# A two-layer hybrid decoder trunk: gate units between the latent units, a third kept column block, alternating merge banks, and a three-matmul MoE scatter

### What does this kernel compute?

```python
def rmsnorm(x, gain):
    xf = x.astype(jnp.float32)
    y = xf * lax.rsqrt(jnp.mean(xf * xf, axis=-1, keepdims=True) + NORM_EPS)
    return (y * gain.astype(jnp.float32)).astype(x.dtype)

def moe_swiglu(h, w_router, w_gate, w_up, w_down):
    logits = (h @ w_router).astype(jnp.float32)
    top_val, top_idx = lax.top_k(logits, TOP_K)          # TOP_K = 2 of N_EXPERTS = 8
    top_w = jax.nn.softmax(top_val, axis=-1)
    combine = jnp.sum(jax.nn.one_hot(top_idx, N_EXPERTS, dtype=jnp.float32) * top_w[..., None], axis=-2)
    y = jnp.zeros_like(h)
    for e in range(N_EXPERTS):
        y = y + combine[..., e:e + 1] * swiglu(h, w_gate[e], w_up[e], w_down[e])
    return y

def reference(x, p, positions, ...):                     # x (1, 512, 1024), DEPTH = 2
    for i in range(DEPTH):
        h = rmsnorm(x, mix_norm[i])
        proj = h @ w_in[i]
        (fq, fk, fv, fz, dq, dk, dv, cq, ckv, kr, gates) = jnp.split(proj, split_at, axis=-1)
        o_fox = causal_block_attention(...)              # 6 heads x 64
        o_dil = dilated_attention(...)                   # 6 heads x 64
        q_c = to_heads(rmsnorm(cq, mla_q_norm[i]) @ w_uq[i], MLA_HEADS)      # cq, ckv: 256 wide
        q_c = jnp.concatenate([q_c[..., :64], rope(q_c[..., 64:], positions)], axis=-1)
        kv_c = to_heads(rmsnorm(ckv, mla_kv_norm[i]) @ w_ukv[i], MLA_HEADS)
        ...
        o_mla = causal_block_attention(q_c, k_c, kv_c[..., 64:], mla_scale)  # 4 heads
        g_fox, g_dil, g_mla = jnp.split(jax.nn.sigmoid(gates), N_BRANCHES, axis=-1)
        merged = (g_fox * (from_heads(o_fox) @ w_br_fox[i])
                  + g_dil * (from_heads(o_dil) @ w_br_dil[i])
                  + g_mla * (from_heads(o_mla) @ w_br_mla[i]))
        x = x + merged @ w_out[i]
        h = rmsnorm(x, ffn_norm[i])
        if i % 2 == 0:
            x = x + swiglu(h, w_ffn_gate[j], w_ffn_up[j], w_ffn_down[j])     # D_FF 2816
        else:
            x = x + moe_swiglu(h, ...)                                       # D_FF_EXPERT 1408
        g = jax.nn.sigmoid(rmsnorm(x, ple_norm[i]) @ w_ple_gate[i])
        x = x + g * (p[i] @ w_ple_proj[i])
    return rmsnorm(x, final_norm)
```

### What was edited?

- Latent stage: the four latent units alternate between banks 3 and 7; two kept gate units (KEPT_EARLY) are run behind them during the dilated attention, and the normalised ckv gets its own tiles (ck_hi, ck_lo) and is normalised ahead of the query heads. The dilated attention's plan has 66 steps instead of 50, the latent attention's 56 instead of 48.
- Merge: three column blocks are kept instead of two, so the loop has 5 turns; their branch products alternate between banks 0 to 2 and 3 to 5, and the sigmoids of the kept gates are taken in place, one block ahead.
- MoE: the scatter of a block is three matmuls with 128 rows instead of two with 128 rows and two with 32. The third has the high parts of slots 128 to 159 in rows 0 to 31, their low parts in rows 32 to 63, and zeros below. The slot weights are made by matmuls of 160 columns, and VectorE applies them to the down product as it leaves PSUM, no longer after the turn. The scatter runs one f earlier.

```diff
-KEPT = 2
+KEPT, KEPT_EARLY = 3, 2
...
-LATENT_STEPS = 6 * KC + 2
-KEPT_STEPS = 3 * KEPT * KC
+LATENT_STEPS = (6 + KEPT_EARLY) * KC + 2
+KEPT_STEPS = (3 * KEPT - KEPT_EARLY) * KC
-DIL_PLAN = ((9, 0, 1, 1, 1), (6, 0, 1, 1, 1), (5, 0, 1, 1, 1), (5, 0, 1, 1, 1), (5, 0, 1, 1, 1), (2, 0, 1, 1, 1))
-MLA_PLAN = ((10, 1, 2, 2, 1), (6, 1, 2, 2, 1), (5, 1, 2, 2, 1), (3, 1, 2, 2, 1))
+DIL_PLAN = ((11, 1, 2, 1, 1), (6, 1, 2, 1, 1), (6, 1, 2, 1, 1), (6, 1, 2, 1, 1), (5, 1, 2, 1, 1), (2, 1, 2, 1, 1))
+MLA_PLAN = ((12, 1, 2, 2, 1), (8, 1, 2, 2, 1), (7, 1, 2, 2, 1), (5, 1, 2, 2, 1))
...
-        kept = at("kept", [P, 3 * KEPT, T], F32, at2 + 5120)
+        kept_at = (at0 + 61440, at0 + 63488, at0 + 59392) + tuple(at2 + 5120 + 2048 * n for n in range(6))
+        kept = [at(f"kept{n}", [P, T], F32, kept_at[n]) for n in range(3 * KEPT)]
...
-                load(rows(a["w_uq"][l], 2), 2, MLA_HEADS * QK_M)
-                load(rows(a["w_ukv"][l], 2), 2, MLA_HEADS * P)
-                for m in range(KC - KEPT, KC):
-                    for b in range(3):
-                        load(cols(w_in, KC, C_GATES + b * D + m * P), KC, P)
+                for n in range(3 * KEPT):
+                    if n == KEPT_EARLY:
+                        load(rows(a["w_uq"][l], 2), 2, MLA_HEADS * QK_M)
+                        load(rows(a["w_ukv"][l], 2), 2, MLA_HEADS * P)
+                    load(cols(w_in, KC, C_GATES + n % 3 * D + (KC - KEPT + n // 3) * P), KC, P)
...
-                if i < 32:
+                if i < (4 + KEPT_EARLY) * KC:
                     u, k = divmod(i, KC)
                     if k == 0:
                         if u == 1:
                             pe.wait_ge(rope_ready, t.rope_ready.now())
-                        elif u == 2:
-                            pe.wait_ge(raw_ready, t.raw_ready.next(2))
-                            pe.wait_ge(sq_ready, t.sq_ready.now() + 2)
-                        elif u == 3:
+                        elif u in (2, 3):
+                            pe.wait_ge(raw_ready, t.raw_ready.next())
+                            pe.wait_ge(sq_ready, t.sq_ready.now() + u - 1)
+                        elif u >= 4:
                             pe.wait_ge(root_ready, t.root_ready.next())
                         unit_of[0] = next_unit()
-                    bank = (3, 7, 7, 3)[u]
-                    last = product(ps[:, bank, :], unit_of[0], [(k * P, k)], h_hi, h_lo, first=(k == 0), last=(k == KC - 1))
+                    last = product(ps[:, FILL_BANKS[u % 2], :], unit_of[0], [(k * P, k)], h_hi, h_lo, first=(k == 0), last=(k == KC - 1))
                     if k == KC - 1:
                         last.then_inc(unit_done, t.unit_done.inc())
-                    if i == 19:
-                        norm_sums(2, 3)
-                elif i < 48:
-                    part, j = divmod(i - 32, KC)
+                    if i in (27, 35):
+                        pe.wait_ge(raw_ready, t.raw_ready.next())
+                        norm_sums(2, 3 if i == 27 else 7)
+                elif i < (6 + KEPT_EARLY) * KC:
+                    part, j = divmod(i - (4 + KEPT_EARLY) * KC, KC)
                     hd, k = divmod(j, 2)
                     if j == 0:
-                        if part == 0:
-                            pe.wait_ge(raw_ready, t.raw_ready.next(2))
-                            pe.wait_ge(sq_ready, t.sq_ready.now() + 2)
                         pe.wait_ge(hlo_ready, t.hlo_ready.next(2))
                         unit_of[0] = next_unit()
                     if k == 0:
-                        if part == 0 and hd == 1:
-                            pe.wait_ge(root_ready, t.root_ready.next())
-                        elif part == 0 and hd >= 2 or part == 1 and hd < 2:
+                        if part == 0 and hd < 2:
+                            pe.wait_ge(gate_kept, t.gate_kept.next())
+                        elif part == 0 or hd < 2:
                             pe.wait_ge(rope_ready, t.rope_ready.now())
-                        elif part == 1:
+                        else:
                             pe.wait_ge(v_ready, t.v_ready.now())
                     n = P if part else QK_M
-                    last = product(ps[0:n, FILL_BANKS[hd % 2], :], unit_of[0], [(k * MLA_HEADS * n + hd * n, k)], cn_hi, cn_lo, first=(k == 0), last=(k == 1))
+                    last = product(ps[0:n, FILL_BANKS[hd % 2], :], unit_of[0], [(k * MLA_HEADS * n + hd * n, k)],
+                                   ck_hi if part else cn_hi, ck_lo if part else cn_lo, first=(k == 0), last=(k == 1))
                     if k == 1:
                         if hd < MLA_HEADS - 1:
                             last.then_inc(head_done, t.head_done.inc())
                         else:
                             last.then_inc(unit_done, t.unit_done.inc())
-                if i == 33:
-                    norm_sums(2, 7)
-                if i in (35, 37, 39, 41):
-                    latent_rotated((i - 35) // 2)
-                if i in (43, 45, 48, 49):
-                    latent_turned((43, 45, 48, 49).index(i))
+                if i in (51, 53, 55, 57):
+                    latent_rotated((i - 51) // 2)
+                if i in (59, 61, 64, 65):
+                    latent_turned((59, 61, 64, 65).index(i))
...
-                def branches():
+                def branches(bank0):
                     s = next_unit()
-                    pe.wait_ge(mlo_ready, t.mlo_ready.now())
                     for b, (c0, c1) in enumerate(((0, 3), (3, 6), (6, 8))):
-                        last = product(ps[:, 3 + b, :], s, [(c * P, c) for c in range(c0, c1)], o_hi, o_lo)
+                        last = product(ps[:, bank0 + b, :], s, [(c * P, c) for c in range(c0, c1)], o_hi, o_lo)
                     last.then_inc(unit_done, t.unit_done.inc())
                     t.mlo_ready.add()
 
                         product(ps[:, b, :], next_unit(), block_cols(KC), h_hi, h_lo).then_inc(unit_done, t.unit_done.inc())
                         t.sig_ready.add()
                     pe.wait_ge(olo_ready, t.olo_ready.now())
-                    branches()
+                    pe.wait_ge(mlo_ready, t.mlo_ready.now())
+                    branches(3)
+                pe.wait_ge(sig_ready, t.sig_ready.now())
                 for m in range(KEPT):
-                    branches()
-                    t.sig_ready.add(3)
+                    if m:
+                        pe.wait_ge(mlo_ready, t.mlo_ready.now(back=1))
+                    branches(m % 2 * 3)
+                t.sig_ready.add(3 * KEPT)
...
-                    for tile, (j0, _) in enumerate(SLOT_TILES):
-                        pe.wait_ge(y32_ready, t.y32_ready.now(back=1))
-                        for k in range(KC // 2):
-                            last = nc.tensor.transpose(ps[:, 6 + tile, k * P:(k + 1) * P],
-                                                       y_t[:, half * (KC // 2) + k, j0:j0 + P], ident)
-                        last.then_inc(y_turned, t.y_turned.inc())
-                        t.y32_ready.add()
+                    pe.wait_ge(ylo_ready, t.ylo_ready.now())
+                    for k in range(KC // 2):
+                        last = nc.tensor.transpose(ps[:, 6, k * P:(k + 1) * P], y_t[:, half * (KC // 2) + k, 0:P], ident)
+                    last.then_inc(y_turned, t.y_turned.inc())
+                    for k in range(KC // 2):
+                        last = nc.tensor.transpose(ps[0:2 * REST, 7, k * P:(k + 1) * P], y_t[:, half * (KC // 2) + k, P:WIDE], ident)
+                    last.then_inc(y_turned, t.y_turned.inc())
+                    t.ylo_ready.add(2)
...
-                    for tile, (j0, _) in enumerate(SLOT_TILES):
-                        for b in range(TB):
-                            last = nc.tensor.transpose(ps[:, 4 + tile, b * P:(b + 1) * P],
-                                                       sel[:, b, j0:j0 + P].bitcast(F32), ident)
-                        last.then_inc(sel_turned, t.sel_turned.inc())
-                    pe.wait_ge(y32_ready, t.y32_ready.now())
-                    for tile, (j0, _) in enumerate(SLOT_TILES):
-                        for b in range(TB):
-                            last = nc.tensor.matmul(ps[:, 6, tile:tile + 1], sel[:, b, j0:j0 + P].bitcast(F32),
-                                                    comb_e[:, b, :], start=(b == 0), stop=(b == TB - 1))
+                    for b in range(TB):
+                        last = nc.tensor.transpose(ps[:, 4, b * P:(b + 1) * P], sel[:, b, 0:P].bitcast(F32), ident)
+                    last.then_inc(sel_turned, t.sel_turned.inc())
+                    for b in range(TB):
+                        last = nc.tensor.transpose(ps[0:2 * REST, 5, b * P:(b + 1) * P], sel[:, b, P:WIDE].bitcast(F32), ident)
+                    last.then_inc(sel_turned, t.sel_turned.inc())
+                    pe.wait_ge(ylo_ready, t.ylo_ready.now())
+                    for b in range(TB):
```

(175 more changed lines are left out.)

46 lines of the change are left out of this document (16 added, 30 removed).

### Where does the old version spend its time?

The page is one execution under the profiler, slowest core; times in us unless marked ns, Lnnn a source line. Parts: engine busy times, 40 slices in busy tenths (PEclk is TensorE's granted clock), DMA queues, the critical chain, the costliest instruction groups (busy, mean ns, idle before and its releaser), DMA issues.

```text
span 2510.6 us, 31772 instructions
## 1 busy us (share of the span) xinstructions
PE 2300.9 (92%) x11686; PEld 1871.1 (75%) x11687; DVE 869.0 (35%) x1654; ACT 733.7 (29%) x1168; POOL 516.5 (21%) x217
## 2 busy tenths in 40 slices
PE   5998899888999997799889998699999999999976
PEld 4765468776888886576546876499989989989955
DVE  7444422244212245635452224502222122122154
ACT  4333444325532324433443432310000010000034
POOL 1321124432444442232112443000000000000002
PEclk8999999998999998899999998789999999999988
DMA  4311023322332332231101332176666575675602
GB/s 98 84 51 32 26 59 92 101 76 67 92 109 84 103 98 59 53 84 51 32 26 52 100 94 66 34 214 181 176 196 180 167 201 170 180 196 164 184 18 67
DMA packets 507756, 258.22 MB, mean 103 GB/s; under 512 B 21526, under 2 KB 504342, under 8 KB 507682
## 3 DMA queue, kind: packets, MB, share of 16 engines
q1 hardware_dynamic: 507618, 257.20, 36.5%
q0 software_dynamic: 64, 0.02, 0.0%
HBM read 255.07 MB, written 2.10 MB: 102 GB/s over the span
## 4 chain that ended last, share of the span: by engine, by line
PE 50%; issue 40%; DVE 5%; ACT 3%; POOL 1%; DMA 0%; DVEq 0%; ACTq 0%; POOLq 0%; SPq 0%
PE ps L742 14%; PE ps L743 14%; PE ps L744 14%; PE ps L817 3%; PE ps L792 2%; PE ps L804 2%; POOL w_lo L674 1%; DVE rstd L1745 1%; ACT w_hi L1323 1%; DVE tmp L2199 1%; DMA x_tok<-in_x_dram 0%; PE ps L881 0%; PE ps L781 0%; DVE scan L2014 0%; DVE probs L1804 0%
## 5 line engine op out<-in xcount | busy, mean ns | idle before, releaser
L674 POOL TENSOR_TENSOR w_lo<-w_raw,w_hi 128x1024 fp32r<-128x1024 f32 (+2 forms) x211 | 515.0, 2441 | 1963.4 <-ACT w_hi L1323 1963.4
L742 PE MATMUL ps<-h_hi,w_hi 128*128 128x512 f32 x1240 | 514.5, 415 | 65.7 <-DVE h_lo L1755 25.6
L743 PE MATMUL ps<-h_lo,w_hi 128*128 128x512 f32 x1240 | 491.7, 397 | 0.0
L744 PE MATMUL ps<-h_hi,w_lo 128*128 128x512 f32 x1240 | 491.2, 396 | 0.0
L1323 ACT ACTIVATE w_hi<-w_raw 128x1024 fp32r<-128x1024 f32 (+1 forms) x211 | 242.5, 1150 | 631.5 <-PE ps L744 631.3
L742 PEld LDWEIGHTS ps<-h_hi,w_hi 128*128 128x128 f32 x1240 | 239.5, 193 | 134.4 <-issue 64.4
L1098 PE MATMUL ps<-hg,ring_a 128*128 128x160 f32 x2048 | 301.4, 307 | 0.9 <-DVE hg L2125 0.9
L1098 PEld LDWEIGHTS ps<-hg,ring_a 128*128 128x128 f32 x2048 | 289.0, 195 | 13.6 <-issue 13.6
L744 PEld LDWEIGHTS ps<-h_hi,w_lo 128*128 128x128 f32 x1240 | 237.8, 192 | 51.6
L743 PEld LDWEIGHTS ps<-h_lo,w_hi 128*128 128x128 f32 x1240 | 238.7, 192 | 48.9 <-issue 5.3
L1589 ACT ACTIVATE silu<-ps 128x160 f32<-128x160 f32 x88 | 26.7, 303 | 416.7 <-PE ps L1098 416.7
(11 more groups left out here) (240 smaller groups left out, 2991.8 us busy)
## 6 DMA issues: line engine op xcount, KB each, us to landing
w_raw<-in_w_in_dram SPq DMA_DIRECT2D x92, 512.0 KB, 3.7
ring_a<-in_w_exp_gate_dram SPq DMA_DIRECT2D x64, 512.0 KB, 3.8
ring_a<-in_w_exp_up_dram SPq DMA_DIRECT2D x64, 512.0 KB, 4.4
ring_b<-in_w_exp_down_dram SPq DMA_DIRECT2D x32, 704.0 KB, 5.6
ring_a<-in_w_exp_down_dram SPq DMA_DIRECT2D x32, 704.0 KB, 5.2
ring_b<-in_w_exp_gate_dram SPq DMA_DIRECT2D x24, 512.0 KB, 4.1
ring_b<-in_w_exp_up_dram SPq DMA_DIRECT2D x24, 512.0 KB, 4.6
w_raw<-in_w_ffn_gate_dram SPq DMA_DIRECT2D x22, 512.0 KB, 3.8
```

The source lines that it names most:

```text
L674: nc.gpsimd.tensor_tensor(w_lo[:, s, 0:n * width], w_raw[:, s, 0:n * width], w_hi[:, s, 0:n * width].bitcast(F32), ALU.subtract).then_inc( ...
L742: nc.tensor.matmul(dst, wh, hi[:, k, :], start=(first and i == 0), stop=False)
L743: nc.tensor.matmul(dst, wh, lo[:, k, :], start=False, stop=False)
L744: matmul = nc.tensor.matmul(dst, wl, hi[:, k, :], start=False, stop=(last and i == n - 1))
```

### What were the times without the change?

| | |
|---|---|
| median of 3 runs | 2513.51 us (2512.41 to 2514.11) |
| the profiled execution | 2512.41 us, span 2510.6 us |
| mean granted TensorE clock | 0.951 |
| TensorE matmul busy | 2300.9 us (92%) |
| TensorE weight load busy | 1871.1 us |
| VectorE, ScalarE, GpSimd busy | 869.0, 733.7, 516.5 us |
| HBM read | 255.07 MB |
| TensorE's waits, 150 to 650 us, without those for m_lo, h_lo, w_lo and the norms' sum | 21.6 us (9.0 for q_m, 3.8 pt, 2.2 ckv_raw, 2.2 cq_raw, 1.8 k_m, 1.3 kept, 0.6 tmp, 0.5 v_m, 0.2 rstd) |
| 1700 to 2300 us (experts) | TensorE busy 99.2% in each 100 us, DMA share 0.62 to 0.65, VectorE busy 19.6 to 21.0 us in each |

### What was expected?

TensorE was taken to bound the kernel almost everywhere. 52 us for attention and merge plus about 32 us for the MoE summed to 84 us, so 2430 us, range 2408 to 2460; faster 0.95, same 0.02, slower 0.03.

### What happened to the run time?

| | before | after |
|---|---|---|
| median | 2513.81 us (2512.41 to 2517.01, 4 runs) | 2399.68 us (2398.47 to 2403.88, 4 runs) |
| profiled execution, span | 2512.41, 2510.6 us | 2403.88, 2402.0 us |
| mean granted TensorE clock | 0.951 | 0.964 |

The account below looks back on a forecast made before the run.

Parts of the forecast that it names:

- the sum forecast for the attention and the merge: Attention and merge, both layers: 2 x 30 = 60 us less, cut to 52 us.
- The sum for the MoE: MoE: scatter 21 us, combine weights 6.5 us and a 5.5 us wait, with small costs against them about 32 us less.
- the scatter's term: MoE scatter block: 1.31 us for four matmuls; a fourth less is 0.33 us, times 64 is 21 us.
- the clock in the expert stage: MoE experts: the forecast named no clock gain among its MoE terms.
- 15 us a layer for the merge: End of the last loop branch: 36 us for two kept blocks, 26 us for three; with work leaving the loop, net about 15 us.
- 15 for the attention: Attention waits of 21.6 us in layer 0: gate units and second latent normalised copy cover about 12 us, some 3 us slow clock.
- The cut of 8 us: Attention and merge: 60 us cut to 52 because ACT and VectorE get new points to wait at.
- Slot weights and wait: MoE: combine weights from 15.9 to 9.4 us, 6.5 less; the 5.5 us wait ahead of the selection's turn falls away.
- The feared losses: Longer attention filler delays weight splitting or ScalarE's copies, and VectorE work holds expert banks, eating all gain: 2525 us; slower 0.03.

### Why was the prediction too small: the MoE gave 59 us, not 32?

The direction was right, and so was the sum forecast for the attention and the merge, in part by luck. The sum for the MoE was 27 us too small: the scatter's term was mis-sized, and the clock in the expert stage was put at nothing.

- **Attention and merge, forecast 52 us: the sum held, one of its terms did not.** The traces of the two kernels put 50.6 us on everything ahead of the MoE, and a kernel with that part of the change alone took 2462.93 us, 51.6 us less than before. The forecast was 15 us a layer for the merge and 15 for the attention, 60 us in all, cut to 52 for new waits of ScalarE and VectorE. The merge gave 15.7 and 15.0 us (layers 0 and 1), with the 16.5 us of gate products that it handed to the attention taken off: it held. The attention gave 10.1 and 13.1 us, with those 16.5 us counted in: too little, above all because in layer 0 TensorE's waits there went from 21.6 to 14.2 us, 7.4 less where 12 were forecast. A further 3.6 us went in the unchanged feed-forward part of layer 0, in one profiled execution. The cut of 8 us made up for this by luck, as it stood for something else. Of the three gate units moved, two took up 7.4 us of idle time in layer 0 for 11 us of work, and one filled next to nothing (the stage grew by 5.4 us for 5.5). What each part of the new attention plan is worth was not tried by itself.
- **The merge.** TensorE's waits for VectorE's merge (for m_lo, the low part of the merged block) went from 14.5 to 3.4 us in layer 0, and the granted clock of the loop, merge and output projection from 0.95 to 1.00. With all three kept blocks in one set of banks again the changed kernel took 2444.38 us, 44.7 us more: each of the three waits 6.3 to 6.5 us for the merge before it and then starts at half clock. One of these three waits a layer is new against the kernel before, so the 44.7 us are not all gain over that kernel, but the third kept block pays only with the second set of banks.
- **The scatter, forecast 0.33 us a block and 21 us in all: the term that was mis-sized.** The prediction took a fourth of the block's 1.31 us for one matmul of four. Between expert matmuls the distance from block to block fell by 0.61 us, 34 us in 56 blocks. The removed matmul is worth 0.23 us of it. The other 0.38 us is the change of row count: with 32-row matmuls every matmul of a block started 0.31 to 0.34 us behind the one ahead of it, with 128 rows all but the first about 0.23 us, and the 32 expert matmuls behind were 0.10 us slower. The last 8 blocks, which have no expert matmuls between them, took 8.1 us less; before, the last five of them ran at half clock (0.52), after none. With all four matmuls kept and only their rows made 128 the kernel took 2483.44 us, 31 us less: 20 us in the distances, 6.5 us in the last 8 blocks and 5 us in the clock of the expert stage. With the third matmul of the changed kernel cut to the 64 rows that hold data it took 24.9 us more. The trace of before had the sign: the scatter's matmuls stood 0.33 us apart, the other ones of 512 columns 0.23 us.
- **The clock in the experts, forecast nothing: 8 to 9 us.** From one expert's first down product to the next's the trace of before has 94.6 us, but 97.9 us twice, and 89.8 us for the last and shorter one, where it was 88.1 us once the slot-weight matmuls moved 80 columns: 3.3 + 3.3 + 1.7 = 8.3 us. In these three the granted clock fell to 0.5, which is 1.2 GHz, in or right behind the matmuls of one column that follow a wait of 0.78 us. The prediction priced the one-column matmuls by their own 15.9 us and the wait by its 5.5 us, and neither by what it does to the clock. The kernel before with 80 columns in place of one took 10.5 us less; with the scatter one step earlier (which removes the wait) it took 14.9 us less, 9.4 beside the wait's 5.5, and neither had a fall there. The change does both, so it keeps these us once.
- **Slot weights and wait, forecast 6.5 and 5.5 us: near, and as forecast.** From their first start to the next matmul's the slot weights' matmuls took 1.09 us an expert instead of 1.71, 5 us in eight; the wait of 5.5 us is gone.
- **The sum of the MoE.** 34 us (scatter between expert matmuls), 8 (its last 8 blocks), 8 (the clock's falls), 5 and 5.5 us are some 61 us, and the traces have 58.7: the stretch ahead of the first expert's down product grew by 1.4 us and that behind the last scatter matmul by 1.0 us.
- **The feared losses, by late weight splitting, ScalarE's order and held banks: did not come in the traces.** TensorE's waits for w_lo, the low part of a split weight, are 17.0 us before and after, and an expert's period after has TensorE busy for 88.17 of 88.17 us.

The main causes of the 114 us are thus two. In the layers' attention and merge, 51.6 us by the run of that part alone: by the traces 37 us less idle time in the two layers, 22 us of it at the waits for the merge, and 17 us less at the slow clock, with the 3.6 us of the feed-forward part against them. In the MoE, 59 us by the traces, and more than half of it by one thing: with full rows alone in the scatter the kernel took 31 us less, the clock that this gives back included. The removed matmul (0.23 us of each block), the rest of the clock's falls, the wait and the slot weights' matmuls make up the rest. The forecast missed the row count and the clock; why a change of row count costs this stays open, the traces show only where.

The Trainium skill, page "TensorE: Matmul & The Clock Gate", section "Part 3: Packing small matmuls — row/col tiling", says in a list that a weight load overlaps with matmuls in flight only when its row group differs, while its text ahead of that also lets a load run ahead when it goes to the background weight buffer. This case's trace does not agree with the list: the load for the third 128-row matmul, of the same rows as the one ahead, started at 1868.69 us together with that one, while the load for 32 rows behind a 128-row matmul started at 1847.12 us, together with its own matmul. The same page, section "Why this matters for your kernels", puts a single matmul with K = 32 (32 rows) at the time of one with K = 128. For the length of one matmul the trace agrees (0.38 us for the second of 32 rows, 0.39 and 0.40 us for ones of 128); in the stream it does not carry over, as two with 32 rows cost 0.38 us a block more than two with 128.

### What carries over to other kernels?

Take the distance between the starts of equal matmuls from the trace, and where one group stands wider than another of the same column count, find the reason before pricing a removal. In this kernel a short block in a stream of full-row matmuls was cheaper with zeros in its unused rows than with fewer rows, by 25 us for one of 64 rows and 31 us for two of 32 (what the clock gave back included). Where TensorE waits for an accumulator to be merged, a second set of banks can be worth the wait and the half-clock stretch behind it; and a short wait followed by matmuls of one column can cost more in clock than in itself.

### What did the runs show of the hardware that was not expected?

- A matmul of 64 rows and 512 columns between matmuls of 128 rows cost 0.39 us more than one of 128 rows (block to block 5.43 against 5.04 us), and a pair of 32-row matmuls 0.38 us more than a pair of 128 rows (5.65 against 5.27 us).
- In a stage with TensorE busy for 99% the granted clock fell to 1.2 GHz for some 3 to 7 us, in three of the seven periods of the kernel before, and in none when either a wait of 0.78 us or the one-column streaming behind it was gone. In the kernels that kept both, the number of falls and the time lost to them differed (two of 1.7 us with 128 rows in the scatter; two of 3.3 and two of 1.7, without the last period, with the attention and merge part alone).
- Of eight scatter blocks in a row the last five ran at half clock (15.5 us in all, granted clock 0.52 from 2396.5 us on) where two of four matmuls had 32 rows, and at full clock (9.0 us, 1.00) with all at 128 rows and no other change. All four traces with 32-row matmuls show the fall, the four with 64 or 128 rows do not. Why is not shown.
